# Rotary partner rows made by ScalarE copies and VectorE shuffles instead of TensorE permutation matmuls

**Trace summary.** The page is one execution under the profiler, slowest core; times in us unless marked ns, Lnnn a source line. Parts: engine busy times, 40 slices in busy tenths (PEclk is TensorE's granted clock), DMA queues, the critical chain, the costliest instruction groups (busy, mean ns, idle before and its releaser), DMA issues.

```text
span 4247.4 us, 40412 instructions
## 1 busy us (share of the span) xinstructions
PE 3950.2 (93%) x13224; PEld 2023.6 (48%) x13224; DVE 2656.8 (63%) x4869; ACT 1086.0 (26%) x2166; POOL 802.8 (19%) x1089
## 2 busy tenths in 40 slices
PE   8978889999989999999989999999989889999997
PEld 3633344444444444444444444334334447777775
DVE  6785877889654368887785449999688421321213
ACT  1124102212144122122155122222125541220211
POOL 5440005555000000000000019996000000000000
PEclk9979999999999999999999999999999999999998
DMA  4352114445221111122110212121210093112121
GB/s 145 122 138 80 60 60 145 146 146 162 75 91 46 64 70 60 65 79 71 64 56 35 79 52 77 54 70 65 69 66 12 1 272 107 68 60 74 67 80 44
DMA packets 157636, 349.76 MB, mean 82 GB/s; under 512 B 21488, under 2 KB 103920, under 8 KB 135824
## 3 DMA queue, kind: packets, MB, share of 16 engines
q1 hardware_dynamic: 124112, 274.74, 19.3%
q0 software_dynamic: 33344, 72.68, 5.8%
HBM read 334.33 MB, written 55.16 MB: 92 GB/s over the span
## 4 chain that ended last, share of the span: by engine, by line
PE 78%; DVE 14%; ACT 4%; issue 2%; DMA 1%; SPq 0%; POOL 0%; DVEq 0%; ACTq 0%; POOLq 0%
PE ps L1041 34%; PE ps L1039 16%; PE ps L1054 12%; DVE t_t L2173 5%; PE ps L1218 3%; PE ps L1258 3%; PE ps L1269 3%; PE ps L1102 2%; DVE arena L2441 1%; DVE arena L2128 1%; PE ps L1405 1%; PE ps L1078 1%; DVE threshold_tried L2177 1%; ACT arena L1646 1%; PE ps L1062 1%
## 5 line engine op out<-in xcount | busy, mean ns | idle before, releaser
L1041 PE MATMUL ps<-arena,weight_ring 128*128 128x512 f32 x3936 | 1725.3, 599 | 34.9 <-DVE arena L2457 16.6
L1041 PEld LDWEIGHTS ps<-arena,weight_ring 128*128 128x128 f32 x3936 | 751.8, 192 | 997.8 <-issue 968.7
L2173 DVE TENSOR_SCALAR_CACHE_REDUCE t_t<-arena,threshold_tried 128x384 bf16<-128x384 f32 (+13 forms) x448 | 661.8, 1477 | 10.9
L1039 PE MATMUL ps<-arena,weight_ring 128*128 128x288 f32 x2592 | 637.2, 409 | 16.4 <-DVE arena L1985 11.1
L1039 PEld LDWEIGHTS ps<-arena,weight_ring 128*128 128x128 f32 x2592 | 495.5, 191 | 155.5 <-issue 12.7
L1054 PE MATMUL ps<-arena,weight_ring 128*128 128x512 f32 (+1 forms) x1360 | 520.3, 545 | 3.9 <-DVE arena L2063 3.5
L2441 DVE SCALAR_TENSOR_TENSOR arena<-arena,ffn_conv_w 128x512 f32<-128x512 f32 x352 | 281.9, 801 | 338.5 <-ACT ffn_carry L1906 244.7
L1054 PEld LDWEIGHTS ps<-arena,weight_ring 128*128 128x128 f32 x1360 | 251.8, 205 | 264.9 <-issue 259.7
L1890 ACT COPY arena<-ffn_carry 128x2 f32<-128x2 f32 x176 | 33.9, 192 | 1176.5 <-PE ps L1041 816.2
L2412 DVE TENSOR_TENSOR arena<-arena,ps 128x512 f32<-128x512 f32 (+1 forms) x96 | 67.3, 701 | 329.4 <-PE ps L1039 197.4
L981 POOL DMA_DIRECT2D out_y<-arena x3 | 2.7, 895 | 1321.1 <-DVE arena L1985 1152.4
(11 more groups left out here) (229 smaller groups left out, 3653.4 us busy)
## 6 DMA issues: line engine op xcount, KB each, us to landing
weight_ring<-in_w_pairs SPq DMA_DIRECT2D x165, 1024.0 KB, 4.8
weight_ring<-in_w_down SPq DMA_DIRECT2D x64, 704.0 KB, 4.1
gathered_k<-in_k_t POOLq DMA_DIRECT2D x256, 64.0 KB, 2.1
gathered_v<-in_v_t POOLq DMA_DIRECT2D x256, 64.0 KB, 2.1
arena<-gathered_k SPq DMA_DIRECT2D x64, 256.0 KB, 5.5
arena<-gathered_v SPq DMA_DIRECT2D x64, 256.0 KB, 3.3
arena<-in_x_t SPq DMA_DIRECT2D x8, 1024.0 KB, 9.7
gathered_idx<-in_idx_t POOLq DMA_DIRECT2D x256, 32.0 KB, 2.0
```

The lines of the kernel that those rows point to most:

```text
L1039: ins = mm(bank[:, half, :], w, src[:, half, :], start=start, stop=stop)
L1041: ins = mm(bank, w, src, start=start, stop=stop)
L2173: step(W.tensor_scalar(junk, S, TRY[:, :].bitcast(F32), 0.0, ALU.is_ge, ALU.add, accum_out=COUNT[:, :]))
```

**Starting point.**

| what | value |
|---|---|
| three runs | 4258.03, 4252.46, 4251.48 us; median 4252.46 |
| span of the profiled execution (its own time) | 4247.4 us |
| TensorE busy | 3950.2 us (93%), 13224 matmuls |
| VectorE busy | 2656.8 us (63%) |
| ScalarE busy | 1086.0 us (26%) |
| share of TensorE in the chain that ended last | 78% |
| tile 0, key and query part, 96 to 183 us: TensorE / VectorE / ScalarE busy | 83.2 / 63.6 / 12.3 us of 87 |
| sample tile, 183 to 236 us | 50.7 / 36.4 / 10.0 us of 53 |
| tile 1, key and query part, 490 to 564 us | 73.6 / 53.2 / 8.3 us of 74 |
| tile 3, key and query part, 2389 to 2462 us | 72.5 / 34.1 / 7.8 us of 73 |

**Computes.**

```python
def rope(x, pos):
    half = x.shape[-1] // 2
    inv = jnp.power(jnp.float32(ROPE_THETA), -jnp.arange(half, dtype=jnp.float32) / half)
    ang = pos.astype(jnp.float32)[:, None] * inv[None, :]
    cos = jnp.cos(ang)[:, None, :]
    sin = jnp.sin(ang)[:, None, :]
    xf = x.astype(jnp.float32)
    x1, x2 = xf[..., :half], xf[..., half:]
    return jnp.concatenate([x1 * cos - x2 * sin, x2 * cos + x1 * sin], axis=-1).astype(x.dtype)

def partial_rope(x, pos):
    return jnp.concatenate([rope(x[..., :IDX_ROPE_DIM], pos), x[..., IDX_ROPE_DIM:]], axis=-1)
...
    q = rope(q.reshape(B, T, N_HEADS, HEAD_DIM), pos)
    k = rope(k.reshape(B, T, N_KV_HEADS, HEAD_DIM), pos)
    v = v.reshape(B, T, N_KV_HEADS, HEAD_DIM)
    qi = partial_rope(qi.reshape(B, T, IDX_HEADS, IDX_DIM), pos)
    ki = partial_rope(layernorm(ki, g_ik, b_ik)[:, :, None, :], pos)[:, :, 0]
```

**Patch.** The ten permutation matmuls of each tile are gone; the mean and variance matmuls of the indexer key stay. For the key and the queries (partner 32 rows away) ScalarE copies four blocks of 32 rows from the group's bank to the auxiliary bank, crossed over, right after its copy to `RAW`. For the indexer (partner 16 rows away) VectorE shuffles the rows of `RAW` within each 32 into `T2`, and multiplies in place. TensorE's waits on the banks change with it: groups wait for ScalarE's copies (`raw_full`, `turned`). The token blocks stand in one row.

```diff
@@ -39,6 +39,7 @@
 NEG = -1e30
 IN_PAIRS = 9
 OUT_PAIRS = KT_D // 2
+HALF_TURN = [(r + 16) % 32 for r in range(32)]
 UP_PAIRS = FT
 DOWN_HALVES = 2 * KT_D
 GATE_PAIRS = KT_D // 2
...
...
@@ -1071,12 +1073,11 @@
                     ins = product(t, bank, w[:, m, k, :], t.xn(k), k == 0, k == KT_D - 1)
                 ins.then_inc(mm_done, 1)
 
-            def to_aux(t, ready, matrix, src):
-
-                pe.wait_ge(ready, n.next(ready))
-                pe.wait_ge(aux_free, n.next(aux_free))
-                mm(AUXB[aux[0] % 2][:, 0:t.n], mat[matrix], src, start=True, stop=True).then_inc(aux_full, 1)
-                aux[0] += 1
+            def key_mean(t, ready, value, bank, src):
+
+                pe.wait_ge(ready, value)
+                pe.wait_ge(aux_free, 7 * t.q + 3 - bank)
+                mm(AUXB[bank][:, 0:t.n], mat["mean64"], src, start=True, stop=True).then_inc(aux_full, 1)
 
             def unit_bank(kind, count):
 
@@ -1124,6 +1125,11 @@
                         if j >= 2:
 
                             pe.wait_ge(glu_done, 4 * t.q + j - 1)
+                        elif t.sample:
+                            pe.wait_ge(turned, 5 * t.q)
+                        elif not t.glu_first:
+
+                            pe.wait_ge(turned, 5 * t.q + 3 + 2 * j)
                         s = weights()
                         for m in range(2):
                             bank = banks[(j if t.glu_first else j + 1) % 2][m]
@@ -1154,27 +1160,21 @@
                 if t.sample:
 
                     pe.wait_ge(l_read, blocks[4].logit0)
-                to_aux(t, raw_full, "swap64", RAW[:, 0, 0:t.n])
-                to_aux(t, raw_full, "mean64", RAW[:, 1, 0:t.n])
+                key_mean(t, raw_full, 10 * t.q + 2, 1, RAW[:, 1, 0:t.n])
                 for p in range(1, 5):
                     s = weights()
                     if p == 1 and t.glu_first:
                         pe.wait_ge(glu_done, 4 * t.q + 4)
+                    if p == 2:
+                        pe.wait_ge(turned, 5 * t.q + 1)
+                    elif p > 2:
+
+                        pe.wait_ge(raw_full, 10 * t.q + 2 * p - 2)
                     group(t, banks[p % 2][0], s, 0, t.x1)
                     if p == 1:
-                        to_aux(t, var_in, "mean64", T3[:, 0:t.n])
+                        key_mean(t, var_in, t.q + 1, 0, T3[:, 0:t.n])
                     group(t, banks[p % 2][1], s, 1, t.x1)
-                    if p == 1:
-                        to_aux(t, kin_full, "swap32", RAW[:, 1, 0:t.n])
-                    else:
-                        for m in range(2):
-                            to_aux(t, raw_full, "swap32" if p <= 3 else "swap64", RAW[:, m, 0:t.n])
-                half = t.blocks // 2
-                for b in range(half):
-                    token_block(b)
-                for m in range(2):
-                    to_aux(t, raw_full, "swap64", RAW[:, m, 0:t.n])
-                for b in range(half, t.blocks):
+                for b in range(t.blocks):
                     token_block(b)
                 if not t.glu_first:
                     glu_pairs()
@@ -1667,24 +1667,37 @@
 
                 if t.glu_first:
                     glu_pairs()
+                def partner(src, use, scale):
+
+                    if t.sample and use == 0:
+                        ac.wait_ge(l_read, blocks[4].logit0)
+                    ac.wait_ge(aux_free, 7 * q + max(use + 1, 2))
+                    for r in range(0, P, 32):
+                        ins = A.mul(AUXB[use % 2][r:r + 32, 0:w], src[r ^ 32:(r ^ 32) + 32, :], scale)
+                    ins.then_inc(turned, 1)
+
                 for m in range(2):
                     ac.wait_ge(mm_done, base + 1 + m)
                     if t.glu_first:
                         ac.wait_ge(glu_done, 4 * q + 3 + m)
                     A.copy(RAW[:, m, 0:w], PP[m][:, 0:w]).then_inc(raw_full, 1)
+                    if m == 0:
+                        partner(PP[0][:, 0:w], 0, 1.0)
 
                 ac.wait_ge(cen_full, q + 1)
                 A.activation(T3[:, 0:w], RAW[:, 1, 0:w], ACT.Square).then_inc(var_in, 1)
 
-                ac.wait_ge(aux_full, 12 * q + 3)
+                ac.wait_ge(aux_full, 2 * q + 2)
                 std(RS[:, 0, 0:w], AUXB[0][:, 0:w], 1.0, std_a)
                 for p in range(1, 5):
                     for m in range(2):
                         ac.wait_ge(mm_done, base + 2 * p + m + 1)
 
                         ac.wait_ge(rope_done, 10 * q + 2 * p + m - 1)
-                        A.mul(RAW[:, m, 0:w], PP[2 * (p % 2) + m][:, 0:w], 1.0 if p <= 2 else 0.125)\
-                            .then_inc(raw_full, 1)
+                        src, scale = PP[2 * (p % 2) + m][:, 0:w], 1.0 if p <= 2 else 0.125
+                        A.mul(RAW[:, m, 0:w], src, scale).then_inc(raw_full, 1)
+                        if p > 2:
+                            partner(src, 2 * p + m - 3, scale)
                 def token_block(b):
                     toks[0] += 1
                     ac.wait_ge(tok_full, toks[0])
...
@@ -2022,24 +2035,27 @@
                 ve.wait_ge(std_b, 3 * t.g + 3)
                 normalise(t.rs(), t.h, t.h, 3, y_full)
 
-            def next_aux():
-                ve.wait_ge(aux_full, n.next(aux_full))
-                aux[0] += 1
-                return AUXB[(aux[0] - 1) % 2]
-
-            def rope(t, raw, table, dst):
+            def rope(t, raw, table, dst, use=None):
 
                 w = t.n
 
                 if ropes[0]:
                     ve.wait_ge(rope_done, ropes[0])
                 ropes[0] += 1
-                W.tensor_tensor(T1[:, 0:w], raw, t.rope[:, table, 0:w], ALU.mult)
-                S = next_aux()
-                W.tensor_tensor(T2[:, 0:w], S[:, 0:w], t.rope[:, table + 1, 0:w], ALU.mult).then_inc(aux_free, 1)
-                n.next(aux_free)
-
-                ve.wait_ge(aux_free, n.now(aux_free, 2))
+                sin = t.rope[:, table + 1, 0:w]
+                if use is None:
+
+                    W.stream_shuffle(T2[:, 0:w], raw, HALF_TURN).then_inc(dve_step, 1)
+                    W.tensor_tensor(T1[:, 0:w], raw, t.rope[:, table, 0:w], ALU.mult)
+                    ve.wait_ge(dve_step, n.next(dve_step))
+                    step(W.tensor_tensor(T2[:, 0:w], T2[:, 0:w], sin, ALU.mult))
+                else:
+                    W.tensor_tensor(T1[:, 0:w], raw, t.rope[:, table, 0:w], ALU.mult)
+                    ve.wait_ge(turned, n.next(turned))
+                    W.tensor_tensor(T2[:, 0:w], AUXB[use % 2][:, 0:w], sin, ALU.mult).then_inc(aux_free, 1)
+                    n.next(aux_free)
+
+                    ve.wait_ge(aux_free, n.now(aux_free, 2))
                 W.tensor_tensor(dst, T1[:, 0:w], T2[:, 0:w], ALU.add).then_inc(rope_done, 1)
 
             def in_proj(t, before):
@@ -2079,15 +2095,13 @@
                 if t.glu_first:
                     glu_pairs()
                 ve.wait_ge(raw_full, n.next(raw_full))
-                rope(t, RAW[:, 0, 0:w], 0, t.kt[:, 0:w])
+                rope(t, RAW[:, 0, 0:w], 0, t.kt[:, 0:w], 0)
 
                 ve.wait_ge(raw_full, n.next(raw_full))
-                S = next_aux()
-                W.tensor_tensor(RAW[:, 1, 0:w], RAW[:, 1, 0:w], S[:, 0:w], ALU.subtract).then_inc(cen_full, 1)
+                ve.wait_ge(aux_full, 2 * q + 1)
+                W.tensor_tensor(RAW[:, 1, 0:w], RAW[:, 1, 0:w], AUXB[1][:, 0:w], ALU.subtract).then_inc(cen_full, 1)
 
                 ve.wait_ge(cen_full, q + 1)
-                n.next(aux_full)
-                aux[0] += 1
                 ve.wait_ge(std_a, n.next(std_a))
                 W.reciprocal(RS[:, 0, 0:w], RS[:, 0, 0:w]).then_inc(aux_free, 1)
                 n.next(aux_free)
@@ -2104,7 +2118,10 @@
                     for m in range(2):
                         ve.wait_ge(raw_full, n.next(raw_full))
                         dst = (t.qi if p <= 2 else t.queries)[:, 2 * ((p - 1) % 2) + m, 0:w]
-                        rope(t, RAW[:, m, 0:w], 2 if p <= 2 else 0, dst)
+                        if p <= 2:
+                            rope(t, RAW[:, m, 0:w], 2, dst)
+                        else:
+                            rope(t, RAW[:, m, 0:w], 0, dst, 2 * p + m - 3)
                     if p == 1 and before is not None:
                         ffn_norm(before)
                     between(p)
```

More of the change, by code:

```diff
@@ L477, in build @@
         raw_full = sem("raw_ready")
-        aux_full = sem("aux_ready")
+        aux_full = sem("idx_key_mean_ready")
+        turned = sem("partner_rows_ready")
         aux_free = sem("aux_bank_free")
@@ L996, in _ @@
             n = Counts(pe)
-            item, sqs, aux, toks, su = [0], [0], [0], [0], [0]
+            item, sqs, toks = [0], [0], [0]
             mm = nc.tensor.matmul
@@ L1971, in _ @@
             n = Counts(ve)
-            aux, ropes, tapped = [0], [0], {}
+            ropes, tapped = [0], {}
             W = nc.vector
```

**After the run.** Faster: a run takes 0.78% less time than it did.

The kernel after the change takes 4220.03 us (4 runs, 4217.35 to 4222.81) beside 4251.97 us for the kernel before: ratio 0.9922, 95% interval 0.9908 to 0.9936. The profiled execution spans 4217.1 us, 30.3 us less than the 4247.4 us of before.

What follows compares the result with a forecast made beforehand. The prediction took TensorE to set the pace of every prompt tile in the input projection. Gains of 17 us (tiles 1 to 3) and 18 us (tile 0, sample tile), less 4 us for selection work, gave 4221 us, range 4206 to 4237.

Steps and rivals of the forecast that it cites:

- main mechanism: Input projection: TensorE sets the pace of every prompt tile; removing ten permutation matmuls saves 8.6 us per wide tile.
- 17 us for tiles 1 to 3: Net gain of 5.6 us per tile after about 3 us more waiting for ScalarE before the mean matmul.
- 18 us for tile 0 and the sample tile: 12 us from VectorE's shorter tail, 5 us of TensorE's own, sample tile's 4 us, of which weight loads may eat some.
- 4 us for selection work: Taken off the 35 us sum for VectorE's selection work sitting in the same slots.
- Half the price in the sample tile: Assumption that the narrow sample tile's permutation matmuls cost half a wide tile's, 4 us.
- The rival by which the matmuls had filled idle time: Put-back run: gain is waits TensorE and VectorE no longer share; under 10 us return, 4220 to 4230 us; no chance given.
- The second gain: Tile 0: partners of a pair no longer wait behind the next pair's groups, so rotary steps lag less; 12 us.
- half of the 24 us tail: Tile 0: VectorE ends 24 us after TensorE's last group; two fewer lagging stages remove about half, 12 us.
- TensorE's own saving in tile 0: Tile 0: 5 us counted for TensorE beside the 12 us from VectorE's shorter tail.
- a part for weight loads: Sample tile: weight loads may eat some of its 4 us; no separate size given.
- the loss in tiles 1 to 3: Before the mean matmul ScalarE needs 4.3 us, so TensorE waits about 3 us more than its earlier 1.2 us.
- The feared case: Quarter copies and ScalarE's in-order queue hold up banks and token blocks by over 10 us per tile; about 4265 us; slower 0.03.

**Why the prediction was right.**

The forecast of 4221 us (4206 to 4237) met a measured 4220.03 us beside 4251.97 us before. The main mechanism was right and was shown by putting the work back; that the number fits to 1 us is luck, since three terms missed and cancelled. The forecast took 17 us for tiles 1 to 3, and they gave 10.3; it took 18 us for tile 0 and the sample tile, and they gave 20.2 up to the key part of tile 1; it took off 4 us for selection work, and no run shows them. Its parts came out as follows.

**The main cause: matmul time off the engine that sets the pace.** The forecast said that ten permutation matmuls of 0.86 us per wide tile, and ten of about half that in the sample tile, stand on TensorE's path, 38 us in all. With ten matmuls of the same size put back into the changed kernel, for which nobody waits, it took 4263.25 us: 43 us come back. By the rows they cost 38.7 us (four tiles of 8.6 us, and ten at 0.43 us in the sample tile, where the granted clock was 0.50), and by the traces the last tile's token blocks start 38.7 us later. Half the price in the sample tile, which the forecast had assumed, came out because of that low clock: a group of eight matmuls takes 3.41 us there, and 1.93 us in the same tile at full clock. With only the indexer's five partners per tile shuffled, the key parts of tiles 1 to 3 became 3.7, 4.3 and 4.3 us shorter; five matmuls are 4.3 us. The rival by which the matmuls had filled idle time would have brought back less than 10 us.

**The second gain: rotary steps no longer one pair behind.** The forecast put 12 us on this in tile 0. With all matmuls kept and the permutations moved half a pair forward the kernel took 4242.67 us beside 4253.11 us, 10.4 us less; by the traces all of it arises in tile 0 and the sample tile. The kernel with the ten matmuls put back, which has the full effect and no saving on TensorE, is 8.7 us ahead of before at the same place. The cause is VectorE: it has 12 convolution taps, 8 us, behind each pair's rotary steps in tile 0, and the steps of the two query pairs, four and not the two that the forecast names, ended only after TensorE's last group. So VectorE was done 24 us behind TensorE, and the third pair of the sample tile's convolution branch (GLU) waited.

The size, 12 us for 9 to 10, came out for reasons that the forecast doesn't give. It took half of the 24 us tail; in the kernel after a third is gone (VectorE ends at 169.8 us, 16 us behind the last group). But TensorE had other work during most of that tail and waited for VectorE only 3.5 us, so no shorter tail could give more than 3.5 us at that place. The rest of the gain is the low clock behind this wait, which goes with it (3.58 and 3.62 us for two steps of the sample tile that take 1.93 and 1.92 us at full clock, 3.3 us), and the same lag at the sample tile's own end, a group of 3.4 us. The forecast also took only 5 us for TensorE's own saving in tile 0, where its price for a wide tile is 8.6 us. The terms together, forecast as 12 + 5 + 4 less a part for weight loads, 18 us, came to 22.7 us when the sample tile's projection ends and 20.2 us when the key part of tile 1 begins.

**What was mis-sized: the loss in tiles 1 to 3.** The forecast had TensorE wait 3 us longer per tile behind ScalarE, and a gain of 5.6 us per tile, 17 us for three. The wait came out as said, 4.2 us for 1.2, from quarter copies of 0.56 us. But the tiles gained 3.6, 3.9 and 2.8 us, 10.3 in all. What the forecast left out is TensorE's clock. In each of the three tiles the wait was followed by a granted clock of 0.50 (1.2 GHz) where it had stayed at 1.00 (2.4 GHz) before. In tile 3 the mean matmul took 2.08 us in place of 1.13 and the group behind it 8.85 us in place of 6.87, so 0.95 + 1.98 = 2.9 us on top of 2.9 us of waiting. In tiles 1 and 2 the same two took 1.6 and 1.7 us more, 6.2 us for the three tiles, nearly the whole of what was missing. With the matmuls put back the kernel lost 4.7, 4.6 and 5.9 us in these tiles, close to the wait and the clock together (4.5, 4.6 and 5.8). The Trainium skill, page "TensorE: Matmul & The Clock Gate", part on the HAM clock gate, says that the low clock is the resting state and that activity lifts it; the trace agrees, with 0.50 after 4.2 us without a matmul and 1.00 after 1.2 us.

The proof is a change of order alone: with the key's four quarter copies placed behind the copy that the mean matmul needs, TensorE waited 1.7 us, the clock stayed at 1.00, the key parts gained 7.6, 8.1 and 8.1 us, and the kernel took 4208.28 us, 11.7 us less. No copy was saved.

**Costs that stayed small.** The shuffle was priced at 0.7 us and took 0.72. The Trainium skill, page "VectorE: DVE Perf Modes", the perf-mode tier table, puts shuffle and two-input multiply of f32 in SBUF at the same rate; the rows agree, 723 beside 692 ns. A quarter copy was priced as a whole one, 0.6 us, and took 0.56: a quarter of the rows hardly makes it cheaper (128 rows took 0.60 us), while fewer elements along the free dimension do (32 rows by 64 elements took 0.19 us). The page "ScalarE: Activation LUTs" of the Trainium skill, section "Step-by-step: what each stage is for", says that ScalarE writes PSUM faster than SBUF; that would fit 561 beside 597 ns, but no run here copied the same rows to both. The 4 us taken off for VectorE's selection work were not found: the kernel with the key's quarter copies placed last gained 8.1 of the possible 8.6 us in tiles 2 and 3, and the other 0.5 us is a longer wait for ScalarE, 1.7 us for 1.2. In tile 0 and the sample tile the ten matmuls per tile are 12.9 us by the rows, and putting them back cost 14.0 us there.

**The other side.** The feared case was the quarter copies holding up TensorE by over 10 us in every tile, 4265 us. They held it up by 4.7 to 5.9 us in three tiles. Without the saving on TensorE, that is with the matmuls put back, this is enough for a net loss, 4263.25 us, in spite of the gain in tile 0.

**What stays open.** In the traces, kernels that do the same work from some point on differ by up to 8 us behind it: with the indexer's half alone the kernel was 17.3 us ahead at tile 3's token blocks and 9.3 us at the end. By the medians it gains 14.1 us, so some 5 us of this is only that the traced executions are not the median ones. For the other 3 us, one more low-clock stretch in the sample tile's attention (TensorE busy 152.24 us for 150.06) is a part, and the rest was not traced. For that reason whole times here are good to some microseconds, while the shift at one matmul in the projection resolves tenths. That the clock falls because of the wait is shown at two places, each time by a change of order that took the wait away; how long a wait it takes was not measured.

**What to carry to other kernels.**

Work moved from the busiest engine to an idle one is worth its own time there, but look at what stands behind it in the idle engine's queue: a result that the busy engine needs soon goes first, and what only a slack engine needs goes behind it. A wait of a few microseconds on TensorE costs more than itself if the clock falls with it. And where a helper step is issued one pipeline stage late to hide its wait, look at the end of the pipeline: the last stage's consumers start late, and if they have much other work between, that tail can be longer than what was hidden.

**What the hardware showed that was not expected.**

A wait of 4.2 us on TensorE was followed by low clock in three tiles of three. In the last, with some 6 us of it, the loss through the clock, 2.9 us, equalled the added wait; in the other two it was 1.6 and 1.7 us. After 1.2 and 1.7 us of waiting the clock stayed high. In the kernel before, a wait of 3.5 us for VectorE was followed by a clock of 0.50 as well and cost 3.3 us more, so that taking the wait away gave nearly twice its length. A ScalarE copy of 32 rows by 512 elements took 0.56 us, where 128 rows took 0.60 us.
